# The weight sums of Strassen's scheme on GpSimd, in 11 of 22 down pairs

## What was changed

Eleven of 22 pairs use the seven products: 3, 4, 6, 7, 9, 10, 12, 13, 15, 16 and 18, where it was 3, 5, 7, ... 17. GpSimd forms the weight sums, in two buffers. The remainders `t_lo` are written over the sums `t_sum`, so GpSimd waits until TensorE has used the pair of two sums before. The sums of the activations are made in two sets, since the pairs no longer have one stride. The first four multiplications by the last gain move from VectorE to GpSimd. The split activations have seven blocks per pair, not eight. Left out below are the new second index of `t_hi` and `t_lo` in the matmuls and the renamed counts that the last scaling waits for.

```diff
@@ -77,12 +77,14 @@
 
 
 
-S_PAIRS = list(range(3, 18, 2))
+S_PAIRS = sorted([*range(3, 19, 3), *range(4, 17, 3)])
+S_SETS = [S_PAIRS[0::2], S_PAIRS[1::2]]
 S_SLOT = {pair: i for i, pair in enumerate(S_PAIRS)}
-S_SUMS = 4
+S_SUMS = 4 * len(S_SETS)
+S_RING = 2
+S_BLOCKS = 7
 X_ADDS = 6
 X_OUT_AT = (20, 43)
-GAIN_AT = 18
 
 
 C_LN1 = 0
@@ -112,6 +114,10 @@
 
 def sevens_before(pair):
     return sum(is_seven(p) for p in range(pair))
+
+
+def seven_at(k):
+    return DOWN_PAIRS * (k // len(S_PAIRS)) + S_PAIRS[k % len(S_PAIRS)]
 
 
 def is_head_tile(n):
@@ -208,29 +214,30 @@
 
         w_hi_third = sb("w_hi_third", [P, 2, 2 * COLS], F32R)
         w_lo_third = sb("w_lo_third", [P, 2, 2 * COLS], F32R)
-        t_hi = sb("t_hi", [P, 3, COLS], F32R)
-        t_lo = sb("t_lo", [P, 3, COLS], F32R)
+        t_hi = sb("t_hi", [P, S_RING, 3, COLS], F32R)
         last_squares = sb("last_squares", [P, 2, SEQ])
-        under_h = sb("under_h", [P, COLS])
+        u_sum = sb("u_sum", [P, COLS])
 
         over_g = ctx.enter_context(ExitStack())
         y_tok = sb("y_tok", [P, TOK, D_MODEL], scope=over_g)
         lnf_row = sb("lnf_row", [P, D_MODEL], scope=over_g)
         over_g.close()
         g_tok = sb("g_tok", [P, FFT, SEQ])
-        g_hi = sb("g_hi", [P, 2, 8, P], F32R)
-        g_lo = sb("g_lo", [P, 2, 8, P], F32R)
+        g_hi = sb("g_hi", [P, 2, S_BLOCKS, P], F32R)
+        g_lo = sb("g_lo", [P, 2, S_BLOCKS, P], F32R)
 
         over_sums = ctx.enter_context(ExitStack())
-        t_sum = sb("t_sum", [P, 3, COLS], scope=over_sums)
-        u_sum = sb("u_sum", [P, COLS], scope=over_sums)
+        t_sum = sb("t_sum", [P, S_RING, 3, COLS], scope=over_sums)
+        over_sums.close()
+        t_lo = sb("t_lo", [P, S_RING, 3, COLS], F32R, scope=over_sums)
         over_sums.close()
         sums = sb("sums", [P, FT, SEQ])
         conv = sb("conv", [P, FT, SEQ])
         rstd_row = sb("rstd_row", [P, SEQ])
+        under_t = sb("under_t", [P, S_RING * 3 * COLS - 2 * FT * SEQ - SEQ])
         g_sums = sb("g_sums", [P, len(S_PAIRS), 3, P])
-        g_hi_third = sb("g_hi_third", [P, 8, P], F32R)
-        g_lo_third = sb("g_lo_third", [P, 8, P], F32R)
+        g_hi_third = sb("g_hi_third", [P, S_BLOCKS, P], F32R)
+        g_lo_third = sb("g_lo_third", [P, S_BLOCKS, P], F32R)
 
         def pair_hi(r):
             return (w_hi[:, 0:2, :], w_hi[:, 2:4, :], w_hi_third[:])[r % PAIR_RING]
@@ -787,9 +796,9 @@
                 product(banks[1][:, 0, :], 6, hi_b[:, 1, right], lo_b[:, 1, right], False, False)
                 product(others[0][:, 1, :], 1, hi_b[:, 0, right], lo_b[:, 0, right], first, last)
                 pe.wait_ge(t_lo_ready, sevens_before(r) + 1)
-                product(others[1][:, 1, :], 5, t_hi[:, 0, :], t_lo[:, 0, :], first, last)
-                product(others[1][:, 0, :], 4, t_hi[:, 1, :], t_lo[:, 1, :], first, last)
-                product(banks[0][:, 1, :], 3, t_hi[:, 2, :], t_lo[:, 2, :], False, False).then_inc(tile_used, 2)
+                product(others[1][:, 1, :], 5, t_hi[:, own, 0, :], t_lo[:, own, 0, :], first, last)
+                product(others[1][:, 0, :], 4, t_hi[:, own, 1, :], t_lo[:, own, 1, :], first, last)
+                product(banks[0][:, 1, :], 3, t_hi[:, own, 2, :], t_lo[:, own, 2, :], False, False).then_inc(tile_used, 2)
 
             def down_pair(r, banks, others):
                 p = r % DOWN_PAIRS
@@ -1045,11 +1054,11 @@
                     act.wait_ge(t_sum_ready, 4 * k + 2)
                 run(pair_hi(r), pair_raw(r), ACT.Copy).then_inc(hi_ready, 2)
                 if is_seven(r):
-                    if k:
-                        before = max(p for p in range(r) if is_seven(p))
-                        act.wait_ge(tile_used, DOWN_TILE + 2 * (before + 1))
+                    own = k % S_RING
+                    if k >= S_RING:
+                        act.wait_ge(tile_used, DOWN_TILE + 2 * (seven_at(k - S_RING) + 1))
                     act.wait_ge(t_sum_ready, 4 * k + 4)
-                    run(t_hi[:], t_sum[:], ACT.Copy).then_inc(t_hi_ready, 1)
+                    run(t_hi[:, own], t_sum[:, own], ACT.Copy).then_inc(t_hi_ready, 1)
 
             def b_copies(group, tiles_before):
                 act.wait_ge(tile_used, tiles_before)
@@ -1437,18 +1447,18 @@
                              part_hi(r)[:, 4:7, :].bitcast(F32), ALU.subtract)
                 ins.then_inc(g_lo_ready, 1)
 
-            def token_sums(k):
-
-                first, last = S_PAIRS[0], S_PAIRS[-1]
-                step = S_PAIRS[1] - first
-                at = slice(2 * first, 2 * last + 1, 2 * step), slice(2 * first + 1, 2 * last + 2, 2 * step)
+            def token_sums(k, half):
+
+                pairs, slots = S_SETS[half], slice(half, len(S_PAIRS), 2)
+                step = 2 * (pairs[1] - pairs[0])
+                at = slice(2 * pairs[0], 2 * pairs[-1] + 1, step), slice(2 * pairs[0] + 1, 2 * pairs[-1] + 2, step)
                 g11, g21 = g_tok[:, at[0], 0:P], g_tok[:, at[0], P:SEQ]
                 g12, g22 = g_tok[:, at[1], 0:P], g_tok[:, at[1], P:SEQ]
-                s2, s3, s4 = (g_sums[:, :, i, :] for i in range(3))
+                s2, s3, s4 = (g_sums[:, slots, i, :] for i in range(3))
                 if k == 0:
                     dve.wait_ge(g_ready, 2 * (GROUPS - 1))
                 else:
-                    dve.wait_ge(g_sums_ready, k)
+                    dve.wait_ge(g_sums_ready, 2 * k + half - 1)
                 out, in0, in1, op = ((s3, g11, g21, ALU.subtract), (g21, g21, g22, ALU.add),
                                      (s2, g21, g11, ALU.subtract), (s4, g12, s2, ALU.subtract))[k]
                 tt(out, in0, in1, op).then_inc(g_sums_ready, 1)
@@ -1464,7 +1474,8 @@
                     if k in (10, 11):
                         taps(group, k - 10)
                     if last and 3 <= k < 7:
-                        token_sums(k - 3)
+                        token_sums(k - 3, 0)
+                        token_sums(k - 3, 1)
                     if last and k in (12, 13):
                         g_rest(k - 12)
 
@@ -1494,31 +1505,14 @@
             for half in range(2):
                 gate_b(GROUPS - 1, half)
 
-            def weight_sums(r):
-
-
-
-                k = sevens_before(r)
-                both = pair_raw(r)
-                b11, b12 = both[:, 0, 0:COLS], both[:, 0, COLS:2 * COLS]
-                b21, b22 = both[:, 1, 0:COLS], both[:, 1, COLS:2 * COLS]
-                for n in (DOWN_TILE + 2 * r, DOWN_TILE + 2 * r + 1):
-                    dve.wait_ge(raw_landed[n % RAW], landed_value(n))
-                if k:
-                    dve.wait_ge(t_lo_ready, k)
-                tt(t_sum[:, 0, :], b22, b12, ALU.subtract).then_inc(t_sum_ready, 1)
-                tt(b12, b12, b11, ALU.subtract).then_inc(t_sum_ready, 1)
-                dve.wait_ge(t_sum_ready, 4 * k + 2)
-                tt(t_sum[:, 1, :], b22, b12, ALU.subtract).then_inc(t_sum_ready, 1)
-                dve.wait_ge(t_sum_ready, 4 * k + 3)
-                tt(t_sum[:, 2, :], b21, t_sum[:, 1, :], ALU.subtract).then_inc(t_sum_ready, 1)
-
             def lo_pair(r):
                 dve.wait_ge(hi_ready, DOWN_TILE + 2 * r + 2)
                 tt(pair_lo(r), pair_raw(r), pair_hi(r).bitcast(F32), ALU.subtract).then_inc(lo_ready, 2)
                 if is_seven(r):
+                    own = sevens_before(r) % S_RING
                     dve.wait_ge(t_hi_ready, sevens_before(r) + 1)
-                    tt(t_lo[:], t_sum[:], t_hi[:].bitcast(F32), ALU.subtract).then_inc(t_lo_ready, 1)
+                    tt(t_lo[:, own], t_sum[:, own], t_hi[:, own].bitcast(F32),
+                       ALU.subtract).then_inc(t_lo_ready, 1)
 
             def others_out(sweep):
 
@@ -1558,8 +1552,6 @@
 
             for r in range(2, LAST_PAIR + 1):
                 g_rest(r)
-                if r < LAST_PAIR and is_seven(r + 1):
-                    weight_sums(r + 1)
                 lo_pair(r)
                 if r in X_OUT_AT:
                     others_out(r // DOWN_PAIRS)
@@ -1568,11 +1560,8 @@
                     dve.wait_ge(x_added, X_ADDS)
                     for i in range(2 * TOK):
                         add_out(i // TOK, i % TOK, a_banks)
-                if r == DOWN_PAIRS + GAIN_AT:
-                    dve.wait_ge(lnf_landed, 16)
-                    for i in range(2 * TOK):
-                        times_gain(i // TOK, i % TOK, i + 1)
             dve.wait_ge(x_added, 2 * X_ADDS)
+            dve.wait_ge(lnf_landed, 16)
             for i, (c, t) in enumerate(LAST_BANKS):
                 dve.wait_ge(last_done, i + 1)
                 add_out(c, t, b_banks)
@@ -1640,9 +1630,39 @@
                                             rstd_row[:].unsqueeze(1).broadcast_to([P, 2, SEQ]),
                                             ALU.mult).then_inc(gate_ready2, 1)
 
+            def weight_sums(r):
+
+                k = sevens_before(r)
+                own, both = k % S_RING, pair_raw(r)
```

(35 more changed lines are left out.)

## What the kernel has to compute

```python
def reference(x, ln1, w_in, ..., w_ffn_in, conv_w, conv_b, w_ffn_out, ln_f):
    ...
    h = rms_norm(x, ln2[l])
    u = h @ w_ffn_in[l]
    a, b = jnp.split(u, 2, axis=-1)
    a = causal_depthwise_conv(a, conv_w[l], conv_b[l])
    x = x + (jax.nn.gelu(a, approximate=False) * b) @ w_ffn_out[l]   # 256x5632 @ 5632x2048
    return rms_norm(x, ln_f)
```

## The kernel as it stood

| what | us |
|---|---|
| median of 3 runs | 1096.86 |
| the profiled execution's own time | 1096.55 |
| its span, first to last instruction | 1094.7 |
| TensorE (PE) busy | 1083.8 (99%) |
| VectorE (DVE) busy | 774.4 (71%) |
| ScalarE (ACT) busy | 586.0 (54%) |
| GpSimd (POOL) busy | 72.6 (7%) |

### Its profile

One profiled execution on the slowest core, in us unless ns is written; L12 is line 12 of the kernel. 1 busy time (PEld: TensorE's weight loads), 2 busy tenths in 40 slices (PEclk: granted clock), 3 DMA queues, 4 the chain that ended last, 5 costly groups with the idle time before them and its releaser, 6 DMA issues.

```text
span 1094.7 us, 16468 instructions
## 1 busy us (share of the span) xinstructions
PE 1083.8 (99%) x5751; PEld 922.2 (84%) x5751; DVE 774.4 (71%) x1064; ACT 586.0 (54%) x790; POOL 72.6 (7%) x85
## 2 busy tenths in 40 slices
PE   9999999999999999999999999999999999999996
PEld 7888888888888888888888888888888888888885
DVE  6656776666655665665666657566568999989997
ACT  7445555555555454544545545445455666665663
POOL 2000111111000010101101001011010100000000
PEclk9999999999999999999999999999999999999999
DMA  9866555555566666666666666666666555755741
GB/s 342 282 182 183 159 169 153 165 168 165 168 185 185 176 181 195 188 189 189 192 189 185 186 189 190 191 190 185 186 189 191 172 202 187 248 182 182 258 165 77
DMA packets 146455, 206.84 MB, mean 189 GB/s; under 512 B 7555, under 2 KB 76001, under 8 KB 146160
## 3 DMA queue, kind: packets, MB, share of 16 engines
q1 hardware_dynamic: 145552, 204.17, 61.7%
q0 software_dynamic: 544, 1.69, 0.4%
q10 hardware_dynamic: 320, 0.47, 0.1%
HBM read 204.14 MB, written 2.10 MB: 188 GB/s over the span
## 4 chain that ended last, share of the span: by engine, by line
PE 98%; DVE 1%; DMA 0%; issue 0%; ACT 0%; DVEq 0%; ACTq 0%
PE acc L731 15%; PE acc L480 14%; PE acc L482 13%; PE acc L481 13%; PE acc L739 8%; PE bank_tr L731 7%; PE bank_s L731 7%; PE bank_tr L739 4%; PE bank_s L739 4%; PE bank_s L480 2%; PE bank_s L482 2%; PE bank_s L481 2%; PE bank_tr L481 2%; PE bank_tr L480 2%; PE bank_tr L482 2%; PE bank_s L613 0%
## 5 line engine op out<-in xcount | busy, mean ns | idle before, releaser
L1132 DVE TENSOR_TENSOR w_lo<-raw,w_hi 128x1024 fp32r<-128x1024 f32 x292 | 357.8, 1226 | 269.2 <-ACT w_hi L855 266.5
L855 ACT ACTIVATE w_hi<-raw 128x1024 fp32r<-128x1024 f32 x292 | 309.9, 1062 | 405.2 <-PE acc L482 162.0
L731 PE MATMUL acc<-h_both,w_hi 128*128 128x512 f32 x704 | 218.5, 392 | 0.0
L731 PEld LDWEIGHTS acc<-h_both,w_hi 128*128 128x128 f32 x704 | 126.5, 189 | 21.4 <-DVE rstd_row L1483 0.2
L739 PE MATMUL acc<-h_both,w_lo 128*128 128x256 f32 x704 | 141.4, 282 | 0.0
L480 PE MATMUL acc<-w_hi,h_both 128*128 128x512 f32 (+1 forms) x352 | 137.1, 390 | 0.7 <-DVE h_both L1146 0.7
L482 PE MATMUL acc<-w_hi,h_both 128*128 128x512 f32 (+1 forms) x352 | 133.9, 380 | 0.0
L481 PE MATMUL acc<-w_lo,h_both 128*128 128x512 f32 (+1 forms) x352 | 133.8, 380 | 0.0
L739 PEld LDWEIGHTS acc<-h_both,w_lo 128*128 128x128 f32 x704 | 115.4, 191 | 6.9
L731 PE MATMUL bank_tr<-h_both,w_hi 128*128 128x512 f32 x352 | 108.7, 390 | 0.0
L731 PE MATMUL bank_s<-h_both,w_hi 128*128 128x512 f32 x352 | 108.7, 390 | 0.0
(11 more groups left out here) (258 smaller groups left out, 1646.1 us busy)
## 6 DMA issues: line engine op xcount, KB each, us to landing
raw<-in_w_ffn_in SPq DMA_DIRECT2D x176, 512.0 KB, 3.6
raw<-in_w_ffn_out SPq DMA_DIRECT2D x88, 512.0 KB, 4.3
raw<-in_w_in SPq DMA_DIRECT2D x130, 256.0 KB, 3.0
raw<-in_w_out SPq DMA_DIRECT2D x32, 512.0 KB, 3.9
raw<-in_w_in SPq DMA_DIRECT2D x19, 512.0 KB, 9.7
x_res<-in_x SPq DMA_DIRECT2D x3, 512.0 KB, 8.3
decay<-table_decay POOLq DMA_DIRECT2D x1, 1024.0 KB, 8.8
lnf_row<-in_ln_f SPq DMA_DIRECT2D x1, 1024.0 KB, 7.5
```

What stands on the lines that cost most here:

```text
L731: ins = mm(banks[ft // 2][:, ft % 2, :], w_hi[:, slot, q * COLS + ft * P:q * COLS + (ft + 1) * P], h_both[:, 2 * k + q, :, :].rearrange("p ...
L855: run(w_hi[:, n % SPLIT, :], raw[:, n % RAW, :], ACT.Copy).then_inc(hi_ready, 1)
L1132: tt(w_lo[:, n % SPLIT, :], raw[:, n % RAW, :], w_hi[:, n % SPLIT, :].bitcast(F32), ALU.subtract).then_inc(lo_ready, 1)
```

## A guess before measuring

The prediction took TensorE to bound the down projection, with VectorE almost level. From 1096.9 us it took 4.1 us of matmuls and 1.0 us of waiting, giving 1091.8 us, range 1090.0 to 1097.5.

## On the chip

New time over old: 1.0551, so slower.

The changed kernel took 1157.39 us (median of 4 runs, 1156.07 to 1157.82) against 1096.72 us of the kernel before (4 runs). The ratio is 1.0551, 95% interval 1.0532 to 1.0569: slower by 60.7 us, where 1091.8 us was forecast. The profiled execution has a span of 1155.8 us.

What follows compares the result with a forecast made beforehand.

Steps and rivals of the forecast that it cites:

- TensorE's saving, 4.1 us: Down projection: three more pairs per sweep take seven products instead of eight, removing 18 matmuls of 0.229 us, 4.1 us.
- 1.0 us less waiting at changes of pair: Down projection: with four sums per pair taken from VectorE, most of TensorE's wait for it should go, about 1 us.
- The wait of 0.15 us per pair: TensorE's wait for VectorE's weights' remainder, claimed to cost about 0.15 us per pair formed by sums.
- about 13.5 us of work per 15.0 us of three pairs: VectorE's load left in the down projection once four sums of 0.69 us per such pair move to GpSimd.
- GpSimd's 1.54 us per operation: Time assumed for each moved operation on GpSimd: 6.2 us per pair, 12.3 us in each 15.0 us.
- The chain of sums, rounding and remainder for the second of two neighbouring pairs: GpSimd's sums 9.2 us, ScalarE 1.91, VectorE 2.29: 13.6 us with handovers, fitting TensorE's 15.0 us with 1.4 to spare.
- The way to the other side: GpSimd slower beside a full VectorE: at 1.9 us per operation TensorE waits, about 1100 us; slower by over 0.2%: 0.13.

## Review

### Why the prediction was wrong

The main cause: GpSimd's subtractions and VectorE's, each with two operands in SBUF, exclude each other, and VectorE had little room (218.95 us of work in the 230.10 us of the down projection). The prediction put the sums on an engine that was idle and counted them as taken from VectorE. In truth a 128 x 512 subtraction on GpSimd took about 1.04 to 1.09 us from VectorE, more than the 0.69 us in which VectorE does it itself. With 64 such operations added to the kernel before, their results used by nobody, it took 1165.36 us instead of 1096.96; with 64 fills instead, which read nothing, 1096.81 us.

- **TensorE's saving, 4.1 us, and 1.0 us less waiting at changes of pair.** The sum of the two is right. With GpSimd's sums cut to 8 columns and pairs, buffers and waits kept, the kernel took 1092.02 us against 1096.96, 4.9 us less where 5.1 was the sum. The parts were not measured apart. The wait of 0.15 us per pair doesn't follow from the two numbers given for it (0.30 and 0.23 us make 0.07); in the kernel before, the other 0.08 us lies between the next two starts, 929.10 and 929.41 us.
- **VectorE's work: "about 13.5 us of work per 15.0 us of three pairs".** This step failed. It kept each operation of VectorE at its old duration. In the changed kernel its remainders took, from 850 us to the end, 274.6 us (82.9 + 38.4 + 60.3 + 46.2 + 20.5 + 22.5 + 3.8, the page's groups); the same counts at the durations of the kernel before and 0.55 us for the 384-column form make 179.1 us. The 95.5 us between them are 1.04 us for each of GpSimd's 92 operations (88 sums, 4 multiplications by the gain). Three pairs have eight sums, 8 x 1.09 = 8.7 us: 13.5 + 8.7 = 22.2 us, against 15.0 us on TensorE. In the changed kernel the three pairs whose sums began at 923.21 us took 21.3 us.
- **GpSimd's 1.54 us per operation.** Too low: 2.1 to 2.6 us on average in the four lines of the sums. Where VectorE was idle at its start (868.85 us) or adding from PSUM it took 1.29 or 1.30 us.
- **The chain of sums, rounding and remainder for the second of two neighbouring pairs, 13.6 against 15.0 us.** It didn't hold in the changed kernel: from the first sum to the end of the remainder it took 22.7 us (923.21 to 945.87). The six sums took 13.4 us instead of 9.2, and the rounded weights then lay 5.0 us before VectorE came to them (938.64 to 943.59):

```profile
923.21 2.39 POOL L1646 TENSOR_TENSOR t_sum<-raw 128x512 f32<-128x512 f32 x1 [1.97 <-PE acc L490]
...
936.72 1.92 ACT L1055 ACTIVATE w_hi<-raw 128x2048 fp32r<-128x2048 f32 x1 [0.87 <-POOL raw L1647]
...
943.59 2.28 DVE L1510 TENSOR_TENSOR w_lo<-raw,w_hi 128x2048 fp32r<-128x2048 f32 x1
```

The in-place remainders and their wait are not what costs 60 us: they were in the kernel that took 1092.02 us. Whether the chain would also hold with full sums of 1.3 us and no mutual waiting was not tried.
- **The way to the other side.** It named the right place, GpSimd beside a full VectorE, but let only GpSimd become slower (1.9 us, 1100 us in all), and gave a loss 13%. It missed that VectorE pays as well, and VectorE set the pace: it was busy 284.34 of 291.10 us, GpSimd 216.92.

The trace of the kernel before held the warning. In its timeline two of GpSimd's operations meet VectorE's small remainder:

```profile
849.70 1.53 POOL L1639 TENSOR_TENSOR conv<-conv,rstd_row 128x512 f32<-128x512 f32 x1 [40.25 <-ACT conv L1023]
850.00 1.78 DVE L1434 TENSOR_TENSOR g_lo<-g_tok,g_hi 128x512 fp32r<-128x512 f32 x1
...
852.50 1.57 POOL L1639 TENSOR_TENSOR conv<-conv,rstd_row 128x512 f32<-128x512 f32 x1 [1.27 <-ACT conv L1023]
852.84 1.78 DVE L1434 TENSOR_TENSOR g_lo<-g_tok,g_hi 128x512 fp32r<-128x512 f32 x1
```

The operation on VectorE takes 0.69 us everywhere else in the stage: 1.09 us more, twice. The mean of its group, 759 ns, hid them (28 at 0.69 us and two at 1.78). 88 sums times 1.09 us are 96 us of new VectorE time, less the 44 us of sums that leave it, on an engine that was busy 219 us of 230.

TensorE's clock is part of the picture. After its waits the granted clock fell to the lower level of 1.2 GHz for a while: after a wait of 2.70 us it was 0.50 of the full clock from 932.4 to 935.0 us, where matmuls took 0.63 us, elsewhere 0.39. Over the whole down projection the clock was 0.95. The 993 matmuls took 245.12 us of busy time against 225.17 in the kernel with sums on 8 columns. These 20.0 us and the 45.8 us for which TensorE waited for VectorE's remainders come to 65.8 us, where 65.4 us lie between the two kernels (1157.39 and 1092.02). The lower clock is not the cause all the same. It didn't slow VectorE (a remainder of the small kind took 1.75 us at 932.13 us and 1.77 us at the full clock, at 874.98), and VectorE was busy 284 of 291 us, so a faster TensorE would have waited for it longer. And with the old eight pairs, sums still on GpSimd, the kernel lost 27 us at a clock of 0.99. No run held the clock up, so this is argued and not measured.

### What to carry to other kernels

Before moving elementwise work from a full VectorE to an idle GpSimd, look in the timeline for instances where an operation of each overlaps, and compare their durations with the rest of their group: a mean hides them. If VectorE's operations with two operands in SBUF wait for GpSimd's reads, the move gives VectorE nothing unless what one operation takes from it (here 1.09 us) is less than what it did itself (0.69 us). Adding the intended work on a spare buffer to the old kernel, with nobody waiting for it, prices such a move in one run.

### What the runs showed of the hardware

- A 128 x 512 float32 subtraction on GpSimd that reads two blocks in SBUF holds VectorE's subtractions up for up to 1.09 us, of the 1.30 us that it takes undisturbed; VectorE's operation in turn holds GpSimd's up (the one recorded with 2.80 us ended 1.15 us after VectorE's). With 64 of them added to the kernel before, VectorE lost 69.5 us. The Trainium skill, SBUF — State Buffer, section "SBUF: two separate sides", says that the two engines share a pair of ports as an exclusive lock, which a VectorE operation with two SBUF inputs takes against a GpSimd operation that reads SBUF, and that it is held for the whole instruction. The turns of the changed kernel at 870 to 877 us agree with the exclusion. On the length they differ a little: VectorE lost 1.09 us to an operation that takes 1.30 us undisturbed.
- 64 fills of 128 x 512 on GpSimd, which read nothing, passed beside VectorE's subtractions with no loss on either side (527 ns and 0.69 us). The same section of the Trainium skill limits the rule, for a VectorE operation with two SBUF inputs, to GpSimd operations that read SBUF, and the fills agree.
- VectorE's additions with one operand in PSUM were not held up. In the changed kernel two pairs of them ran beside GpSimd's subtractions, each pair in 1.28 us, and GpSimd's stayed at 1.30 us:

```profile
1003.64 1.28 DVE L1545 TENSOR_TENSOR x_res<-x_res,acc 128x512 f32<-128x512 f32 x2 [0.61 <-PE bank_s L490]
1004.15 1.30 POOL L1647 TENSOR_TENSOR raw<-raw 128x512 f32<-128x512 f32 x1
1004.85 1.28 DVE L1545 TENSOR_TENSOR x_res<-x_res,bank_s 128x512 f32<-128x512 f32 x2
1005.53 1.30 POOL L1649 TENSOR_TENSOR t_sum<-raw 128x512 f32<-128x512 f32 x1
```
